# GpSimd in place of VectorE for the block sums of the convolution branch's weights

**Trace summary.** How to read it: one execution, slowest core, us unless ns; L and a number is a source line. 1 busy time by engine, 2 the same in 40 slices (tenths; PEclk the granted TensorE clock), 3 DMA queues, 4 the chain that set the end, 5 groups by cost and what they waited for, 6 DMA issues and landing times.

```text
span 659.4 us, 12109 instructions; the slowest of 8 cores (658.4 to 659.4 us)
## 1 busy us (share of the span) xinstructions
PE 639.2 (97%) x3536; PEld 313.6 (48%) x3536; DVE 433.2 (66%) x916; ACT 344.2 (52%) x696; POOL 179.5 (27%) x251
## 2 busy tenths in 40 slices
PE   6999999999999999999999999999999999999994
PEld 2756444474444445544444444444444444444442
DVE  3677988744778773432476766688686675865656
ACT  4763656544565663223677777733434434435354
POOL 2000512000110100020555766645522322323100
PEclk9999999999999999999999999999999999999999
DMA  8964698920988433066390230084434545454303
GB/s 199 236 194 106 87 156 121 126 35 1 129 118 139 55 44 49 0 78 99 40 153 3 36 47 0 2 161 96 105 105 143 142 103 124 120 137 127 81 17 128
DMA packets 57105, 63.31 MB, mean 96 GB/s; under 512 B 33617, under 2 KB 39889, under 8 KB 57042
## 3 DMA queue, kind: packets, MB, share of 16 engines
q0 software_dynamic: 17632, 27.56, 30.2%
q1 hardware_dynamic: 39120, 34.39, 19.7%
q10 hardware_dynamic: 290, 0.59, 0.3%
HBM read 74.10 MB, written 8.39 MB: 125 GB/s over the span
## 4 chain that ended last, share of the span: by engine, by line
PE 86%; DVE 4%; DMA 4%; issue 3%; ACT 2%; POOL 1%; DVEq 0%; SPq 0%; ACTq 0%; POOLq 0%
PE ps L554 22%; PE ps L493 20%; PE ps L758 11%; PE ps L738 8%; PE ps L663 8%; PE ps L717 7%; PE ps L694 3%; DMA sb_mixT<-x 3%; PE ps L628 2%; PE ps L680 1%; PE ps L650 1%; PE ps L642 1%; PE ps L468 1%; ACT sb_regB L997 1%; PE ps L510 1%
## 5 line engine op out<-in xcount | busy, mean ns | idle before, releaser
L493 PE MATMUL ps<-sb_regA,sb_regB 128*128 128x512 bf16 x712 | 166.4, 378 | 0.5 <-DVE sb_regB L1549 0.5
L493 PEld LDWEIGHTS ps<-sb_regA,sb_regB 128*128 128x128 bf16 x712 | 67.0, 97 | 71.8 <-issue 0.8
L554 PE MATMUL ps<-sb_mixT,sb_regB 128*128 128x512 bf16 x384 | 91.3, 379 | 1.1 <-DVE sb_regB L1464 0.8
L1951 POOL DMA_DIRECT2D sb_regB<-w_in x48 | 26.4, 556 | 222.2 <-PE ps L554 146.7
L554 PE MATMUL ps<-sb_regA,sb_regB 128*128 128x512 bf16 x288 | 70.0, 378 | 0.0
L554 PEld LDWEIGHTS ps<-sb_mixT,sb_regB 128*128 128x128 bf16 x384 | 37.2, 97 | 47.0 <-issue 2.5
L717 PE MATMUL ps<-sb_regB,sb_regA 128*128 128x512 bf16 x256 | 58.0, 379 | 0.0
L738 PE MATMUL ps<-sb_regB 128*128 128x512 bf16 x248 | 56.3, 379 | 1.5 <-DVE sb_regA L1624 0.9
L663 PE MATMUL ps<-sb_wout,sb_regA 128*128 128x512 bf16 x256 | 56.6, 379 | 0.0
L1162 ACT ACTIVATE sb_regB<-ps,sb_regB 128x256 bf16<-128x256 f32 x64 | 35.5, 559 | 29.6 <-DVE sb_regB L1609 29.4
L1022 ACT ACTIVATE sb_kvT<-ps 128x512 bf16<-128x512 f32 (+1 forms) x64 | 34.8, 543 | 30.0 <-PE ps L493 16.9
(11 more groups left out here) (191 smaller groups left out, 1023.1 us busy)
## 6 DMA issues: line engine op xcount, KB each, us to landing
sb_regB<-w_in POOLq DMA_DIRECT2D x48, 256.0 KB, 6.7
sb_mixT<-x SPq DMA_DIRECT2D x16, 512.0 KB, 6.9
sb_regA<-x SPq DMA_DIRECT2D x12, 512.0 KB, 4.6
out<-sb_regA SPq DMA_DIRECT2D x10, 512.0 KB, 2.6
sb_wout<-w_kv POOLq DMA_DIRECT2D x4, 1024.0 KB, 14.0
sb_wout<-w_out POOLq DMA_DIRECT2D x4, 1024.0 KB, 12.9
sb_wout<-w_qt POOLq DMA_DIRECT2D x1, 2048.0 KB, 20.4
sb_wout<-w_xo POOLq DMA_DIRECT2D x1, 2048.0 KB, 19.6
```

The costliest lines, as they stand in the source:

```text
L493: ins = e.matmul(out=ps[:, :], lhsT=wblk[:, slot, k, :], rhs=hT[:, k, 2 + tg * 512:2 + (tg + 1) * 512], start=(k == 0), stop=(k == 7))
L554: ins = e.matmul(out=psf[bank][:, :], lhsT=lhs[:, k, :], rhs=rhs[:, k, :], start=(first and k == 0), stop=(k == 3), skip_group_check=True)
L1951: e.dma_start(out=wblk[:, slot, :, :], in_=w_in_d[col:col + 128, :].rearrange("p (k n) -> p k n", k=8)).then_inc(s_wb[slot], 16)
```

**Timings so far.**

| | before |
|---|---|
| time, median of 3 runs | 662.0 us (661.11 to 697.43) |
| profiled execution: its time, and its span | 661.55 us, 659.4 us |
| spans of the 8 cores | 658.4 to 659.4 us |
| busy: TensorE, VectorE, ScalarE, GpSimd | 639.2, 433.2, 344.2, 179.5 us |
| 101 to 138 us: TensorE, VectorE, GpSimd busy, of 37 | 37.00, 29.47, 5.04 us |
| 152 to 201 us: the same, of 49 | 49.00, 35.40, 4.99 us |
| 201 to 238 us: the same, of 37 | 37.00, 28.15, 3.19 us |
| the 48 block sums on VectorE (lines 1463, 1464, 1467, 1469) | 417 to 426 ns each, 20.1 us in all, first at 86.7 us |
| granted TensorE clock, mean | 0.997 |

**Computes.**

```python
def mixer_sublayer(h, w_in, conv_w, gm_ln_g, gm_ln_b, gm_ws, gm_bs, w_out):
    proj = h @ w_in                                            # (B, S, IN_DIM)
    gb, gc, xa, za, u, v, zb = jnp.split(
        proj, np.cumsum([CONV_DIM] * 4 + [GM_DIM] * 2).tolist(), axis=-1)
    # mixer A: short gated convolution, widened with SiLU gate
    a = gb * causal_depthwise_conv(gc * xa, conv_w)
    a = a * jax.nn.silu(za)
    # mixer B: chunked causal spatial gating, widened with SiLU gate
    bo = chunked_spatial_gating(jax.nn.gelu(u), jax.nn.gelu(v),
                                gm_ln_g, gm_ln_b, gm_ws, gm_bs)
    bo = bo * jax.nn.silu(zb)
    return jnp.concatenate([a, bo], axis=-1) @ w_out           # (B, S, D)

def reference(x, mem, ...):
    h = rms_norm(x, norm_mix_g[l])
    x = x + mixer_sublayer(h, ...)
    h = rms_norm(x, norm_x_g[l])
    m = rms_norm(mem, norm_mem_g[l])
    x = x + memory_cross_attention(h, m, w_q[l], w_kv[l], w_xo[l])
    return rms_norm(x, norm_final_g)
```

**Modification.** The four adds of a pair leave VectorE's program and stand in GpSimd's, in the loop that starts the weight loads: in each pass behind the loads of that pass (and behind the other transfers started there), for the pair of that pass. Operands, results, waits and counts are the same; what differs is the engine and the place. VectorE's order of everything else is kept.

```diff
@@ -1447,27 +1447,6 @@
                         3: (HB(1, 2 * h + 1), HB(0, 2 * h + 1)), 4: (HB(1, 2 * h), TH(2, h))}[no]
             e.tensor_tensor(out=TH(no, h), in0=in0, in1=in1, op=ALU.subtract).then_inc(s_t, 1)
 
-        def dve_sums(e, p, half=None):
-
-            n = 2 * p
-            kind, j, h = QUADS[n]
-            S = SW[:, p % 2, :, :, :]
-            if half != 1:
-                if p == 0:
-                    e.wait_ge(s_T, len(NORM))
-                if p >= 2:
-                    e.wait_ge(s_pr, PNO[7, n - 3])
-                for block in (("gc", "xa") if kind == "X" else ("za", "gb")):
-                    bi = BNO[block, j]
-                    e.wait_ge(s_wb[bi % NSLOT], 16 * (bi // NSLOT + 1))
-                e.tensor_tensor(out=S[:, 0, :, :], in0=WB(n, 1, 0), in1=WB(n, 1, 1), op=ALU.add).then_inc(s_lf, 1)
-                e.tensor_tensor(out=S[:, 2, :, :], in0=WB(n, 0, 0), in1=WB(n, 1, 0), op=ALU.subtract).then_inc(s_lf, 1)
-            if half != 0:
-                e.wait_ge(s_lf, 4 * p + 1)
-                e.tensor_tensor(out=S[:, 1, :, :], in0=S[:, 0, :, :], in1=WB(n, 0, 0), op=ALU.subtract).then_inc(s_lf, 1)
-                e.wait_ge(s_lf, 4 * p + 3)
-                e.tensor_tensor(out=S[:, 3, :, :], in0=WB(n, 0, 1), in1=S[:, 1, :, :], op=ALU.subtract).then_inc(s_lf, 1)
-
         def dve_taps(e, p, only=(1, 2)):
 
             j, h = divmod(p, 2)
@@ -1848,12 +1827,10 @@
             dve_gate(e, 0)
             dve_back(e, 17)
             dve_back(e, 18)
-            dve_sums(e, 0)
             dve_gate(e, 1)
             dve_q12(e, 0)
             dve_q22(e, 0)
             dve_taps(e, 3)
-            dve_sums(e, 1)
             dve_gate(e, 2)
             dve_q12(e, 1)
             dve_q22(e, 1)
@@ -1861,7 +1838,6 @@
             dve_gate(e, 3)
             dve_q12(e, 2)
             dve_q22(e, 2)
-            dve_sums(e, 2)
             dve_gate(e, 4)
             dve_q12(e, 3)
             for j in range(3, 8):
@@ -1877,9 +1853,7 @@
                 dve_q12(e, x0)
                 dve_q22(e, x0)
                 dve_y22(e, x0)
-                dve_sums(e, x0 // 2 + 1, 0)
                 dve_y21(e, x0)
-                dve_sums(e, x0 // 2 + 1, 1)
                 if j == 3:
                     e.wait_ge(s_wsb, 16)
                     e.wait_ge(s_tril, 16)
@@ -1893,9 +1867,7 @@
                 dve_taps(e, 2 * j, (2,))
                 dve_q12(e, x0 + 2)
                 dve_q22(e, x0 + 2)
-                if j < 7:
-                    dve_sums(e, x0 // 2 + 2)
-                else:
+                if j == 7:
                     dve_taps(e, 15)
                 dve_gate(e, 2 * j)
                 dve_q12(e, z1)
@@ -1951,6 +1923,27 @@
                 e.dma_start(out=wblk[:, slot, :, :],
                             in_=w_in_d[col:col + 128, :].rearrange("p (k n) -> p k n", k=8)).then_inc(s_wb[slot], 16)
 
+        def pool_sums(e, p, half=None):
+
+            n = 2 * p
+            kind, j, h = QUADS[n]
+            S = SW[:, p % 2, :, :, :]
+            if half != 1:
+                if p == 0:
+                    e.wait_ge(s_T, len(NORM))
+                if p >= 2:
+                    e.wait_ge(s_pr, PNO[7, n - 3])
+                for block in (("gc", "xa") if kind == "X" else ("za", "gb")):
+                    bi = BNO[block, j]
+                    e.wait_ge(s_wb[bi % NSLOT], 16 * (bi // NSLOT + 1))
+                e.tensor_tensor(out=S[:, 0, :, :], in0=WB(n, 1, 0), in1=WB(n, 1, 1), op=ALU.add).then_inc(s_lf, 1)
+                e.tensor_tensor(out=S[:, 2, :, :], in0=WB(n, 0, 0), in1=WB(n, 1, 0), op=ALU.subtract).then_inc(s_lf, 1)
+            if half != 0:
+                e.wait_ge(s_lf, 4 * p + 1)
+                e.tensor_tensor(out=S[:, 1, :, :], in0=S[:, 0, :, :], in1=WB(n, 0, 0), op=ALU.subtract).then_inc(s_lf, 1)
+                e.wait_ge(s_lf, 4 * p + 3)
+                e.tensor_tensor(out=S[:, 3, :, :], in0=WB(n, 0, 1), in1=S[:, 1, :, :], op=ALU.subtract).then_inc(s_lf, 1)
+
         def pool_stats(e, i, half):
 
             par = i % 2
@@ -2059,6 +2052,12 @@
                 if gi == 0:
                     pool_rs(e, 17)
                     pool_rs(e, 18)
+                if gi == 1:
+                    pool_sums(e, 0)
+                if gi == 2:
+                    pool_sums(e, 1)
+                if j >= 3:
+                    pool_sums(e, 2 * (j - 3) + 2 + half)
                 bi += 2
             for j in range(8):
                 pool_blocks(e, loaded, bi + 1 + PF)
```

**Outcome.** New time over old: 1.0229, so slower.

The kernel after takes 676.57 us (median of 4, 676.26 to 676.80) against 661.56 us for the kernel before on the same chip: a ratio of 1.0229, 95% interval 1.0214 to 1.0245. It is slower by 15 us. (One execution of the kernel before, 697.43 us, was a slow one and isn't part of the ratio.) The profiled execution has a span of 674.9 us (cores 672.2 to 674.9).

What follows compares the result with a forecast made beforehand. The prediction took TensorE to bound the stage of the block products. From 662.0 us it took 0.7 us for the one wait and added 1 us for the conflict: 662.3 us, with a range of 660 to 667 us.

Steps and rivals of the forecast that it cites:

- TensorE bounds the stage of the block products: In the block products TensorE is busy without a gap and waited only once for a block sum, 0.7 us.
- the 20 us taken from VectorE: 48 adds of 0.42 us leave VectorE, which is off the path; only TensorE's one wait, 0.7 us, can go.
- GpSimd has time for the sums: Four adds take GpSimd 4.85 us, a pass about 6 of 12 us; sums are ready some 5 us early.
- The conflict: VectorE's second gate multiply meets GpSimd's new adds in three or four of twelve passes: 0 to 0.5 us each, 1 us in all.
- the size: The gate's second multiply ends about 0.9 to 1.2 us later; the eviction behind moves under 1 us, just inside its slack.
- the 1.29 us: Time of a VectorE bf16 add in SBUF that met a running GpSimd add; the same shape takes 0.42 us.
- a rival with a chance of 0.07: In the block products, a stall over several GpSimd adds: about 2.5 us beyond slack in six passes, 677 us; chance 0.07.

**Why the prediction was wrong.**

- That TensorE bounds the stage of the block products, and that the 20 us taken from VectorE buy almost nothing, was right: the stage took 160.08 us before and 160.07 us with ten of the twelve sets of sums on GpSimd and no gate multiply held.
- That GpSimd has time for the sums and delivers them early enough was right. With GpSimd's sums begun 0.3 to 1.3 us later in five passes, behind the gate, the kernel got faster by 9.9 us.
- The conflict was named: the gate's second multiply on VectorE meets GpSimd's new adds, and TensorE pays by the eviction behind it. Three or four passes were expected to meet so; five did. The step that failed is the size: "it would end about 0.9 to 1.2 us later", so the eviction would move by under 1 us and each meeting cost 0 to 0.5 us. That held in one pass (1.45 us for 0.69, no wait). In the other four the multiply ended 3.1 to 4.0 us later (3.83 and 4.72 us for 0.69), in one of them the eviction behind it moved by 2.5 us, and the four waits came to 8.0 us. The estimate took the hold for the rest of one add. The adds came in a row, three without a break, and in those four passes VectorE got in behind the third.
- The kernel before already held a VectorE multiply over several GpSimd operations once, in a later stage (the gating, 4.38 us for 0.42), beside six of 1.29 us. The prediction took the 1.29 us for its sum and left the 4.38 us to a rival with a chance of 0.07: a stall over several adds in a row, 677 us. The long case was the one that applied in four of five passes. (Both operations in those rows are multiplies, which the prediction calls adds; their shape is that of the adds.) The rival had the right mechanism, but that its time came out so near was partly luck: it had 2.5 us in each of six passes, and measured were 2.7 and three times 1.8 us in four passes, and the rest elsewhere.
- Two terms were missing. At the start of the stage GpSimd's adds drew out VectorE's convolution taps (6.86 us for 5.25) and gate multiplies, and so the evictions of the memory tokens: TensorE began 3.0 us later. And behind the two longest waits, 3.8 and 2.7 us, it ran at a granted clock of 0.50 and 0.53, which cost 2.7 and 1.7 us on the slowest core.

The main cause of the measured outcome, 15 us more: GpSimd's adds, standing in unbroken rows, hold operations of VectorE that read two tiles of SBUF, and TensorE waits for the evictions queued behind them (8.0 us in four passes). It is shown from two sides. Adds of the same shape beside the kernel before, with all sums left on VectorE, made it 33 us slower (695.0 us). Letting GpSimd begin its sums behind the gate in five passes took 9.9 us off (666.7 us), and a wait ahead of each add, with nothing else changed, 9.7 us (666.8 us); with the gate waited for in six passes and the first two sets of sums back on VectorE, the changed stage had its old length again and the kernel took 663.7 us.

The Trainium skill, page "SBUF — State Buffer", section "Who interferes with whom", states that a VectorE instruction with two inputs in SBUF contends with a GpSimd instruction that reads SBUF, that one with at most one such input and outside the 2-port modes doesn't, and that whoever issues first keeps the other blocked for its whole instruction. The traces agree on who is held: the gate multiply with two SBUF inputs went from 0.69 to 3.83 us, the eviction with one stayed at 0.69 us beside the adds. They agree on how long in one pass (1.45 us) and differ in four, where the multiply was held over three GpSimd adds, and in one of these the multiply was the first to start by the profile, by 0.76 us, and still the one held. There the measurement decides.

**What to carry to other kernels.**

Before work goes from VectorE to GpSimd, look at what VectorE does at that time and, for operations with two inputs in SBUF, take as the price up to the whole unbroken row of GpSimd's instructions, not one of them; then compare it with the slack of whatever stands behind in VectorE's queue. If the trace of the kernel before has a single long duration where the two engines meet, don't set it aside: price every meeting by it as well. If GpSimd must have the work, start it behind VectorE's SBUF operations by a semaphore, or break the row with waits: in this kernel either gave back two thirds of the loss.

**What the runs showed of the hardware that was not expected.**

- A VectorE operation that waits for GpSimd can go unserved between adds that follow at once, 1.11 us from start to start, until GpSimd itself waits: it was held over three adds (3.83 us) and, in the later gating stage of two other runs, over four multiplies (5.48 us), and a wait ahead of each add brought one hold from 4.72 to 2.43 us. In other meetings it was served after one add, with no wait of GpSimd there (1.45 us in the kernel after, 1.13 us with the sums behind the gate). What decides is open.
- The hold can begin ahead of the first add's start in the profile. A multiply of 0.69 us that began 0.76 us ahead of it, at 120.53 us, took 4.72 us, and one that began 0.49 us ahead took 4.44 us. GpSimd was starting a transfer just then; yet with no add behind, a multiply beside such a transfer (102.76 us in the kernel before) took 0.69 us, and so did one in the kernel after that began 0.91 us ahead of the first add (107.90 us). Whether the queued add or the transfer opens the hold wasn't tried.
- The slowing is mutual: two of GpSimd's adds beside VectorE's taps took 2.13 us, where they take 1.15 to 1.2 us when VectorE doesn't get in.
- The wait list can name the wrong releaser: the 3.8 us were put down to a GpSimd add, because it ended last. By the code the product behind them doesn't need it, and with the first two sets of sums back on VectorE, so that its operations ahead of the evictions ran undisturbed, the wait was 0.8 us. That run also moved the sums themselves, so the second ground alone would not settle it.
